# A decoder trunk on one core: tile 0 runs ahead over six weight chunks around the three inner norms

### What does this kernel compute?

```python
for i in range(DEPTH):                      # DEPTH = 2
    mod = (silu(c) @ mod_w[i] + mod_b[i])
    sh_m, sc_m, g_m, sh_f, sc_f, g_f = split(mod, 6)
    h = x * (1.0 + sc_m) + sh_m
    y = attention(h, w_qkv, w_o) if i % 2 == 0 else conv_mixer(h, w_in, conv_w, conv_b, w_out)
    x = layer_norm(ALPHA * x + (1.0 + g_m) * y, ln_g[i, 0], ln_b[i, 0])
    h = x * (1.0 + sc_f) + sh_f
    y = square(relu(h @ w1 + b1)) @ w2 + b2
    x = layer_norm(ALPHA * x + (1.0 + g_f) * y, ln_g[i, 1], ln_b[i, 1])
```

### What was edited?

Two further slots for split chunks are laid over `y`, which is not in use there. In the last group ahead of an inner norm PE takes only chunks 0 and 1 for both tiles; tile 0 then goes over chunks 2 to 7 alone, and tile 1 follows over the same six. The turns of tile 0's four parts no longer stand behind the group: part 0 is behind tile 1's chunk 5, part 1 behind chunk 6, parts 2 and 3 behind chunk 7. Chunks 4 and 5 of the last group and 2 and 3 of the next are in the spare slots. DVE normalises tile 0 in one go and splits two more chunks ahead of tile 1's part (`take(n, 3, 1)`); ACT and DVE make the h of tile 0's part 3 before tile 1's part 2.

```diff
@@ -47,6 +47,8 @@
     NG = D // GC
     FC = FF // D
     SLOTS = 4
+    SPARES = 2
+    HELD = SLOTS + SPARES
     ALPHA = (2.0 * DEPTH) ** 0.25
     EPS = 1e-5
     ZSCALE = float(P) ** -0.5
@@ -142,7 +144,7 @@
     N_HEAD_TILES = sum(HEAD_TILES.values())
     HEADS_BLOCK, HEADS_SUM, HEADS_WRITE = 8, 12, 14
     SUMS_AFTER = {20: 2, 36: 3, 51: 4, 65: 5, 80: 6, 92: 7, N_HEADS + 3: 9, N_HEADS + 20: 10}
-    WRITE_AFTER = {21: 2, 40: 3, 55: 4, 69: 5, 84: 6, 96: 7, N_HEADS + 7: 9, N_HEADS + 24: 10}
+    WRITE_AFTER = {21: 2, 40: 3, 55: 4, 69: 5, 84: 6, 96: 7, N_HEADS + 7: 9, N_HEADS + 26: 10}
 
     TWO_TILES = (10, 14, 18, 28, 38, 48, 58, 68, 78, 84, 90)
 
@@ -154,8 +156,9 @@
             return 0 if n < FIRST_STEP + 1 else 2 if n in TWO_TILES else 1
         return int(n < N_HEADS + 20)
 
-    H_HIGH_ORDER = [(0, 0), (0, 1), (0, 2), (1, 0), (1, 1), (1, 2), (0, 3), (1, 3)]
-    H_LOW_ORDER = [(0, 0), (0, 1), (1, 0), (0, 2), (1, 1), (1, 2), (0, 3), (1, 3)]
+    TURN_BEHIND = {5: (0,), 6: (1,), 7: (2, 3)}
+    H_HIGH_ORDER = [(0, 0), (0, 1), (0, 2), (1, 0), (1, 1), (0, 3), (1, 2), (1, 3)]
+    H_LOW_ORDER = [(0, 0), (0, 1), (1, 0), (0, 2), (1, 1), (0, 3), (1, 2), (1, 3)]
 
     def h_highs(n, t, q):
         return n * TT * NG + H_HIGH_ORDER.index((t, q)) + 1
@@ -207,6 +210,10 @@
             k_t = early.enter_context(nc.sbuf_tensor("k_t", [P, KT, T], F32))
             v_tok = early.enter_context(nc.sbuf_tensor("v_tok", [P, TT, D], F32))
             early.enter_context(nc.sbuf_tensor("under_res", [P, TT, D], F32))
+        with ExitStack() as early:
+            early.enter_context(nc.sbuf_tensor("under_hid", [P, 2, KT, T], F32R))
+            spare_high = early.enter_context(nc.sbuf_tensor("spare_high", [P, SPARES, CK, GC], F32R))
+            spare_low = early.enter_context(nc.sbuf_tensor("spare_low", [P, SPARES, CK, GC], F32R))
         hid_high = sb("hid_high", [P, KT, T], F32R)
         hid_low = sb("hid_low", [P, KT, T], F32R)
         y = sb("y", [P, KT, T])
@@ -348,6 +355,28 @@
         g_last, b_last = mod_rows_flat[:, 0:D], mod_rows_flat[:, D:2 * D]
 
         END = W_END - NG + NG - 1
+        LAST = [w + NG - 1 for w in W_TAIL[:LNS - 1]]
+        FIRST = [w + NG for w in W_TAIL[:LNS - 1]]
+
+        def slot_of(n):
+
+            w, j = divmod(n, NCH)
+            if w in LAST and j >= SLOTS:
+                return j if j < HELD else j - HELD
+            if w in FIRST and j < SLOTS:
+                return j + SPARES
+            return n % SLOTS
+
+        def free_after(n):
+
+            w, j = divmod(n, NCH)
+            if w == END:
+                return n - NCH
+            if w in FIRST or w in LAST and j >= HELD:
+                return n - HELD
+            if w in LAST and j >= SLOTS:
+                return w * NCH - SLOTS
+            return n - SLOTS
 
         def chunk_slots(n):
 
@@ -355,7 +384,10 @@
                 halves = [t[:, :, :].rearrange("p k t -> p (k t)").rearrange("p (s c n) -> p s c n", s=SLOTS, c=CK)
                           for t in (h_high, h_low)]
                 return halves[0][:, n % SLOTS], halves[1][:, n % SLOTS]
-            return w_high[:, n % SLOTS], w_low[:, n % SLOTS]
+            slot = slot_of(n)
+            if slot >= SLOTS:
+                return spare_high[:, slot - SLOTS], spare_low[:, slot - SLOTS]
+            return w_high[:, slot], w_low[:, slot]
 
         y_tok = flat(y[:, :, :]).rearrange("p (t d) -> p t d", t=TT)
         rows_loop = flat(stage[:, 0]).rearrange("p (t n) -> p t n", t=TT)
@@ -566,7 +598,7 @@
             def high(n):
 
                 act.wait_ge(raw_in[n % NCH], n // NCH * 16 + 16)
-                act.wait_ge(chunk_mult, n + 1 if n // NCH < END else n - SLOTS + 1)
+                act.wait_ge(chunk_mult, free_after(n) + 1 + CREDIT_SPLIT)
                 act.activation(chunk_slots(n)[0], raw[:, n % NCH], ACT.Copy).then_inc(high_done, 1)
 
             def highs(w, late=None, first=SLOTS):
@@ -729,18 +761,18 @@
                 act.wait_ge(coefs, COEF_DONE[n])
                 make_both(n, 0, 0)
                 make_both(n, 0, 1)
+                make_h(n, 0, 2)
                 root(n, 1)
-                make_h(n, 0, 2)
+                make_h_high(n, 0, 2)
                 make_h(n, 0, 3)
-                make_h_high(n, 0, 2)
                 make_both(n, 1, 0)
+                high(after + SLOTS)
                 make_both(n, 1, 1)
-                high(after + SLOTS)
+                make_h_high(n, 0, 3)
                 make_both(n, 1, 2)
                 high(after + SLOTS + 1)
+                make_both(n, 1, 3)
                 high(after + SLOTS + 2)
-                make_h_high(n, 0, 3)
-                make_both(n, 1, 3)
                 high(after + SLOTS + 3)
                 load_rows(n, g_row, b_row)
 
@@ -1038,7 +1070,7 @@
                 last = (w0 + NG - 1) * NCH
                 for j in range(SLOTS, NCH):
                     step(last + j)
-                    if j == (SLOTS if n < LNS - 1 else NCH - 1):
+                    if j == (HELD - 1 if n < LNS - 1 else NCH - 1):
                         take_both(n, NG - 2)
                 take(n, NG - 1, 0)
                 if n == LNS - 1:
@@ -1047,15 +1079,14 @@
                 variance(n, 0)
                 step(after)
                 newton(n, 0)
-                for q in range(NG - 1):
+                for q in range(NG):
                     normalise(n, 0, q)
+                step(after + 1)
+                step(after + 2)
+                low_h(n, 0, 0)
                 take(n, NG - 1, 1)
-                normalise(n, 0, NG - 1)
                 variance(n, 1)
-                low_h(n, 0, 0)
-                step(after + 1)
                 low_h(n, 0, 1)
-                step(after + 2)
                 newton(n, 1)
                 for q in range(NG):
                     normalise(n, 1, q)
@@ -1064,9 +1095,9 @@
                 low_h(n, 0, 2)
                 low_h(n, 1, 1)
                 step(after + 4)
+                low_h(n, 0, 3)
                 low_h(n, 1, 2)
                 step(after + 5)
-                low_h(n, 0, 3)
                 step(after + 6)
                 low_h(n, 1, 3)
                 step(after + 7)
@@ -1331,11 +1362,12 @@
                         hook()
                     sum_after(w * NCH + j)
 
-            def last_group(w, par, high, low, ready=None):
-
-
+            def last_group(n, par, high, low, ready=None):
+
+
+                w = W_TAIL[n] + NG - 1
                 pe.wait_ge(banks_free, w + BANK0 + 1)
-                alone = 0 if w == END else SLOTS
+                alone = 0 if w == END else NCH - HELD
                 for j in range(alone):
                     if ready:
                         ready(j)
@@ -1348,10 +1380,12 @@
                 ins.then_inc(half_mult, 1)
                 for j in range(alone, NCH):
                     chunk(w, par, j, (1,), high, low).then_inc(chunk_mult, 1)
-
-            def turn_xn(n, t):
-
-                for q in range(NG):
+                    if n < LNS - 1:
+                        turn_xn(n, 0, TURN_BEHIND.get(j, ()))
+
+            def turn_xn(n, t, parts):
+
+                for q in parts:
                     i = (n * TT + t) * NG + q
                     pe.wait_ge(xn_done, i + 1)
                     if i >= NG:
@@ -1373,7 +1407,7 @@
                         if t:
                             ins.then_inc(chunk_mult, 1)
                         elif j == SLOTS - 2:
-                            turn_xn(n, 1)
+                            turn_xn(n, 1, range(NG))
                 for j in range(SLOTS, NCH):
                     pe.wait_ge(h_done, h_lows(n, 1, j * CK // GT))
                     chunk(w, 0, j, range(TT), h_high, h_low).then_inc(chunk_mult, 1)
@@ -1427,9 +1461,8 @@
                 w0 = W_TAIL[n]
                 for g in range(NG - 1):
                     group(w0 + g, g % 2, high, low, ready if g else first_ready, None if g else before)
-                last_group(w0 + NG - 1, (NG - 1) % 2, high, low, ready)
+                last_group(n, (NG - 1) % 2, high, low, ready)
                 if n < LNS - 1:
-                    turn_xn(n, 0)
                     first_group(n)
 
             def mlp(layer):
```

### What does the profiler show before the change?

The page is one execution under the profiler, slowest core; times in us unless marked ns, Lnnn a source line. Parts: engine busy times, 40 slices in busy tenths (PEclk is TensorE's granted clock), DMA queues, the critical chain, the costliest instruction groups (busy, mean ns, idle before and its releaser), DMA issues.

```text
span 2286.0 us, 28087 instructions
## 1 busy us (share of the span) xinstructions
PE 2232.6 (98%) x10862; PEld 1878.6 (82%) x10862; DVE 1680.8 (74%) x1684; ACT 1173.8 (51%) x1506; POOL 33.2 (1%) x55
## 2 busy tenths in 40 slices
PE   6999999999999999999999999999999999999997
PEld 5899987788888888888878888887888888888886
DVE  7899989887776777778778698877665565555557
ACT  5677774475346345445455444436634544543642
POOL 0000022000000000000000000000000000000000
PEclk9999999999999999999999999999999999999999
DMA  9999998789888888888849878866776667656662
GB/s 353 388 387 398 392 331 295 249 303 335 295 285 282 297 286 281 288 302 277 277 158 372 286 279 300 290 222 225 282 237 226 229 227 240 210 186 189 191 224 99
DMA packets 281524, 627.09 MB, mean 274 GB/s; under 512 B 19232, under 2 KB 27952, under 8 KB 279344
## 3 DMA queue, kind: packets, MB, share of 16 engines
q1 hardware_dynamic: 278432, 608.25, 76.9%
q10 hardware_dynamic: 2960, 17.05, 1.9%
HBM read 623.12 MB, written 2.10 MB: 273 GB/s over the span
## 4 chain that ended last, share of the span: by engine, by line
PE 91%; DMA 4%; DVE 2%; ACT 1%; issue 1%; POOL 0%; SPq 0%; ACTq 0%; DVEq 0%
PE bank L1233 27%; PE bank L1235 27%; PE bank L1234 27%; DMA mod_raw<-in_mod_w 3%; PE bank L1223 2%; PE bank L1225 2%; PE bank L1226 2%; PE bank L1243 2%; DVE w_low L887 1%; PE bank L1253 1%; PE bank L1257 1%; DVE mod_acc L843 0%; ACT stage L689 0%; POOL stage L477 0%; DMA res<-in_x 0%
## 5 line engine op out<-in xcount | busy, mean ns | idle before, releaser
L887 DVE TENSOR_TENSOR w_low<-raw,w_high 128x1024 fp32r<-128x1024 f32 x764 | 930.8, 1223 | 521.9 <-ACT w_high L570 520.8
L570 ACT ACTIVATE w_high<-raw 128x1024 fp32r<-128x1024 f32 x764 | 804.2, 1058 | 986.1 <-PE bank L1235 958.0
L1233 PE MATMUL bank<-w_high,h_high 128*128 128x512 f32 x1664 | 655.6, 394 | 4.0 <-issue 2.9
L1235 PE MATMUL bank<-w_high,h_low 128*128 128x512 f32 x1664 | 648.0, 389 | 0.0
L1234 PE MATMUL bank<-w_low,h_high 128*128 128x512 f32 x1664 | 647.9, 389 | 0.0
L843 DVE SCALAR_TENSOR_TENSOR mod_acc<-mod_raw,cond,mod_acc 128x1024 f32<-128x1024 f32 x345 | 442.1, 1281 | 23.7 <-DMA mod_raw<-in_mod_w 21.2
L1233 PE MATMUL bank<-w_high,hid_high 128*128 128x512 f32 x1136 | 443.4, 390 | 0.0
L1235 PE MATMUL bank<-w_high,hid_low 128*128 128x512 f32 x1136 | 442.0, 389 | 0.0
L1234 PE MATMUL bank<-w_low,hid_high 128*128 128x512 f32 x1136 | 442.0, 389 | 0.0
L1233 PEld LDWEIGHTS bank<-w_high,h_high 128*128 128x128 f32 x1664 | 312.5, 188 | 72.9 <-issue 8.0
L1235 PEld LDWEIGHTS bank<-w_high,h_low 128*128 128x128 f32 x1664 | 312.4, 188 | 65.3
(11 more groups left out here) (125 smaller groups left out, 1051.3 us busy)
## 6 DMA issues: line engine op xcount, KB each, us to landing
raw<-in_mlp_w SPq DMA_DIRECT2D x512, 512.0 KB, 4.3
mod_raw<-in_mod_w SPq DMA_DIRECT2D x368, 512.0 KB, 6.5
raw<-in_attn_w_qkv SPq DMA_DIRECT2D x96, 512.0 KB, 9.7
raw<-in_conv_w_in SPq DMA_DIRECT2D x96, 512.0 KB, 5.0
raw<-in_attn_w_o SPq DMA_DIRECT2D x32, 512.0 KB, 5.8
raw<-in_conv_w_out SPq DMA_DIRECT2D x32, 512.0 KB, 4.8
mod_raw<-in_mod_w SPq DMA_DIRECT2D x32, 256.0 KB, 6.4
gate_row<-in_mod_b ACTq DMA_DIRECT2D x4, 1024.0 KB, 7.4
```

The source lines that it names most:

```text
L570: act.activation(chunk_slots(n)[0], raw[:, n % NCH], ACT.Copy).then_inc(high_done, 1)
L887: dve.tensor_tensor(low_, raw[:, n % NCH], high.bitcast(F32), ALU.subtract).then_inc(raw_used, 1)
L1233: pe.matmul(dst, high[:, k, c], wh, start=first, stop=False, skip_group_check=True)
L1235: return pe.matmul(dst, low[:, k, c], wh, start=False, stop=last, skip_group_check=True)
```

### How fast was the old version?

| | before |
|---|---|
| median of 3 runs | 2289.36 us (2288.66 to 2289.88) |
| profiled execution, its own time | 2287.81 us |
| its span in the profile | 2286.0 us |
| PE busy | 2232.6 us (98%) |
| DVE busy | 1680.8 us (74%) |
| ACT busy | 1173.8 us (51%) |
| mean granted clock of PE | 0.998 |
| DVE `low`, one chunk (128x1024), L887 | 1223 ns |
| ACT `high`, one chunk, L570 | 1058 ns |
| PE matmul of 512 columns, L1233 to L1235 | 389 to 394 ns each, overlapping |
| PE waited on the normalised rows (L1361 on L1010) | 5.2 us in all, 3 times, longest 1.7 us |

### Faster or slower?

New time over old: 0.9964, so close to no change.

| | before | changed |
|---|---|---|
| median of 6 runs | 2288.78 us (2288.0 to 2289.88) | 2280.41 us (2279.64 to 2280.6) |
| profiled execution: its own time, its span | 2287.81, 2286.0 us | 2280.41, 2278.6 us |
| PE busy | 2232.6 us | 2233.0 us |
| DVE busy, ACT busy | 1680.8, 1173.8 us | 1678.1, 1171.9 us |

The ratio is 0.9964 (95% interval 0.9954 to 0.9973): 8.4 us less. PE's busy time is the same within 0.4 us, so the gain is time in which PE stood still. It lies at the three norms. The chain of waits of both profiles holds one turn well ahead of each norm and one just behind it; from start to start these stretches are

What follows compares the result with a forecast made beforehand. PE was taken to bound the kernel nearly everywhere, idling at three inner norms; of 3.7 us lost at each, 1.4 us stays, so about 2.2 us is won, 6.6 us in all: 2282.8 us, between 2279.6 and 2286.6.

Steps and rivals of the forecast that it cites:

- The first step: At each inner norm of the kernel before: 32.0 us hold 28.3 us of PE work, so about 3.7 us are lost.
- The second step: After tile 0's last matmul: DVE's low part is there 9.6 us later, just in time, with PE busy until 10.1 us.
- The third step: Loss staying per norm: 0.3 us tile 0's part 1, 0.6 us next group's fourth chunk, 0.5 us hand-overs; 1.4 us of 3.7.
- the 1.74 us wait for the last normalised part: At each norm, behind tile 1's take on DVE: claimed as the largest piece of the 3.7 us loss, 1.74 us.
- The way to the other side: Late splits of chunks 6 and 7, or interleaved turns breaking the pace, stall PE by 4 us per norm: 2291 us.

### Why was the prediction right, and where its terms were off?

The prediction was 2282.8 us (2279.6 to 2286.6); the time is 2280.41 us, 8.4 us less than the 2288.78 us of before. The forecast was 6.6 us less than 2289.36 us, the median of the first three runs of before.

The main cause of the measured outcome: PE used to run out of work before the normalised rows of tile 0 were ready, and now it has enough. From tile 0's last matmul to the next group's first one it takes 9.8 us in the kernel before and 9.9 us in the changed one, since DVE and ACT need that long for the norm; but this time now holds 36 of tile 1's matmuls instead of 24 (2.7 us more work), and no idle time instead of 2.2 us. Each of the three stretches around a norm is 2.6 to 2.7 us shorter, 8.0 us in all.

Most of the gain takes three parts of the change together. (The rows of a tile are normalised and turned, that is transposed, in four parts; the take is the DVE operation that fetches a tile's last quarter of columns from PE's banks.) With the spare slots and the longer run-ahead alone the kernel took 2288.0 us against 2288.3 us before; with DVE's new order alone 2290.9 us. With everything but the early turns it took 2286.1 us against 2288.7 us before: ACT then gets tile 0's first part 2.2 us later and PE idles 1.77 us for it. With everything but DVE's order it took 2291.4 us: the fourth part of tile 0 then stands behind tile 1's take, which the longer run-ahead has moved from T+6.0 to T+9.3 (T is the time of tile 0's last matmul), and PE idles 2.25 us for it. The new order in which ACT and DVE make the parts of h adds about 0.5 us per norm by the trace, though only 0.4 us in all by the medians (2280.8 us without it). It needs the slots: the two orders without them took 2299.3 us, as ACT then stood 2.5 us for a slot and PE 2.6 us for what ACT makes behind it.

- The first step, that each norm costs PE about 3.7 us, was right: in the kernel before, between the end of tile 1 (1180.10) and the first turn behind the next group (1211.97 on PE's timeline) lie 31.9 us, and the work in them takes 28.3 us, so 3.6 us were lost.
- The second step, that ACT and DVE finish tile 0's first part at T+9.6 and PE its tile 1 at T+10.1, was right: DVE's row of the low part ends at T+9.55, and PE went on to the next group at T+9.9 without a stop. The headroom is 0.3 us.
- The third step was the loss that stays, put at 1.4 us: 0.3 us for tile 0's second part, 0.6 us for the next group's fourth chunk, 0.5 us for hand-overs. That was too much; it is the term that was mis-sized. From T to the same turn are 37.44 us in the changed kernel, with 144 matmuls at 0.2267 us (32.6) and 32 turns at 0.12 us (3.8) in them, so 1.0 us stayed. The second part came 0.16 us late and the fourth chunk 0.26 us; the rest, 0.5 us, is as forecast. Hence 2.6 us per norm and not 2.2. (3.7 less 1.4 would have been 2.3 us per norm, 6.9 us in all; the forecast took 2.2 and 6.6.)
- The forecast called the 1.74 us wait for the last normalised part the largest piece of the loss. It is the longest idle stretch, but not a piece that can be won by itself; the sum didn't rest on it. With DVE's new order alone this wait was gone, PE waited 2.29 us for tile 0's first h instead, and its restart came at T+9.6 instead of T+9.8. The last wait before a restart was the one that counted: behind the 1.74 us another chain was hidden, that of ACT's scaling and DVE's low part, which ends at nearly the same time.
- The way to the other side, that the splits of chunks 6 and 7 come late or the turns between chunks break the pace, did not come about: matmuls stand 0.23 us apart through all that tile 0 does alone, and four turns between two chunks took 0.35 us from the first to the next matmul. (Its price was added loosely: a stall of 4 us in place of 3.7 us would give 2290.3 us, not 2291.)
- One term was missing. The clock was taken as full throughout, as it was in the profile before. The three stretches give 8.0 of the 8.4 us, at full clock in both profiles. Other runs of the kernel before were not so even: of 20 further ones, the three at a mean clock of 0.996 took 2289.1 to 2290.7 us, and those at 0.998 took 2287.4 to 2288.3 us, but for one of 2289.3. The six runs of the changed kernel lie between 2279.6 and 2280.6 us. So some tenths of the 8.4 us may come from low-clock restarts that the change does away with; the profile of the kernel before shows none, and this share is argued, not shown.

The Trainium skill, in Perfetto Trace Analysis, section Optimization Strategy, says to look for the gaps on the engine that one is optimising and for the instruction whose semaphore ends them. The trace agrees in so far as PE's idle rows at norm 1 fell from 2.45 to 0.26 us, which is 2.2 of the 2.6 us won there; but closing the gap with a named releaser, 1.74 us on DVE's normalising, gained nothing by itself.

### What carries over to other kernels?

Where PE works on two tiles and a norm of one hides under the other, count from the first tile's last matmul when each engine hands on the first part that PE needs; PE must have work up to that time, and the longest idle stretch in the profile need not be the one that decides. A longer run-ahead, an earlier hand-over and an order of work that doesn't put the urgent part behind the other tile may be worth little or nothing one at a time and all of it together: the run-ahead alone and DVE's order alone gained 0.3 us and lost 2.6 us, and together with the early turns and the order of h they gained 8.4 us. (The early turns alone were not run.) An order that asks for a buffer earlier is only safe with the buffer: moved ahead of other work without a free slot, a single split stopped ACT for 2.5 us and PE for 2.6 us.

### What did the runs show of the hardware?

The restart behind a stop can be at the lower clock. With the DVE order alone, at norm 1, PE did 16 turns in 1.9 us and was idle for 2.29 us; the first matmuls that followed were 0.23 to 0.32 us apart, and then seven in a row 0.43 us, with a granted clock of 0.52 over 3.4 us, that is for the most part at 1.2 instead of 2.4 GHz. With the spare slots alone it happened at norms 0 and 2 (0.50 and 0.52) and not at norm 1 (1.00), behind the same stops (1.37 and 0.48 us idle) at all three, and cost the stretch about 1.3 us. With the DVE order alone it happened at norms 1 and 2 and not at norm 0, behind the same 2.29 us, and cost only 0.3 to 0.4 us: at norm 0 PE idled for another 1.05 us behind the restart, at norm 1 for 0.30 us, so part of the slower pace fell into waits that would have been there anyway. So such a stop costs its own length and, at some restarts and not at others of the same execution, 0.3 to 1.3 us more. What decides between the two is not shown. In the changed kernel, whose longest stop at the norms is 0.28 us, every stretch of 50 us from 50 us onward had full clock; the only lower one is between 40 and 50 us, 0.83, ahead of anything that the change touches.

The Trainium skill, in TensorE: Matmul & The Clock Gate, section Wait — 56ns, not 53.3ns?, gives 426.7 ns from start to start for 512 columns at 1.2 GHz, and the trace agrees (0.43 us). For 2.4 GHz it gives 215.7 ns; these float32r matmuls stand 0.227 us apart, and the measurement decides.
